# A one-core diffusion step: ScalarE's inverse copies ahead of the next pair's work, two product orders, key transposes in one block, and a token-major tail

### What does this kernel compute?

```python
def rwkv_scan(r, w, k, v, kk, a, S0):
    def step(S, inp):
        r_t, w_t, k_t, v_t, kk_t, a_t = inp
        S = (S * w_t[:, :, None, :]
             - jnp.einsum('bhvk,bhk->bhv', S, kk_t)[..., None] * (kk_t * a_t)[:, :, None, :]
             + v_t[..., None] * k_t[:, :, None, :])
        return S, jnp.einsum('bhvk,bhk->bhv', S, r_t)
...
    top_logit, top_idx = lax.top_k(logits, TOP_K)
    top_w = jax.nn.softmax(top_logit, axis=-1)
...
    for e in range(N_EXPERTS):
        out = out + combine[:, e:e + 1] * swiglu(hf, w_gu[e], w_down[e])
```

### Which lines change?

Four parts.

**The inverse copies first.** `doubled` is split in two: `turned_copies` holds the three T copies and `doubled` the three X (or Z) copies. At levels 4, 16 and 64 the T copies now stand ahead of work for the next pair that stood before them: the key square at level 4, e2 and the chunk ends at level 16 (e1 stays ahead), the gate at level 64. At levels 8 and 32 the order is the same. `decays` is split for this into `decays` (e1) and `growths` (e2), and `features` waits for e1 before R and Q and for e2 only before K.

**Opening products by quarter.** In `first_inverse` the four products of two units ran through the two quarters as 0, 1, 1, 0; they now run 0, 1, 0, 1. In level 64's `double` they ran 0, 0, 1, 1, and now 0, 1, 0, 1.

**Keys in one block.** The three KB pieces stand together right after V, ahead of all Q and MV.

**Token-major tail.** The lower of a token's two row numbers comes from an expert below the last, so that row is gathered while the last expert runs, weighted and gated by VectorE between that expert's products (`weigh_low`). After the experts TensorE turns x itself to token-major (40 transposes), VectorE adds the low rows to it (`base`), and then, for each chunk, weights and gates the high row (`weighed_high`), adds (`added`), ScalarE squares with a sum along the row and takes the root, and VectorE scales (`scaled`); the output is token-major. Ahead of the experts this costs two more small VectorE instructions that sort the row numbers, one TensorE transpose and a ScalarE copy of the gate, its store to DRAM and its spread over the partitions with the final norm's weights (three transfers on the ACT queue), and seven small VectorE instructions that swap the weights.

```diff
-PIECES = [(k, i) for i in range(3) for k in ("GK", "GB")] + [("V", 0)] + [(k, i) for i in range(3) for k in ("KB", "Q", "MV")]
+PIECES = [(k, i) for i in range(3) for k in ("GK", "GB")] + [("V", 0)] + [("KB", i) for i in range(3)] + [(k, i) for i in range(3) for k in ("Q", "MV")]
...
+                pool.wait_ge(yo_stored, 48 * NE)
+                for c in range(CH):
+                    pool.indirect_dma_start(hnt[:, c], None, A["rows"][0:(NE - 1) * CAP], rows(0, c),
...
-                        for h in range(2):
-                            ts = token(v, h)
+                        for ts in heads:
...
+                    if lv < 64:
...
+                            for r in range(2):
+                                v = PAIRS[i][r][k]
...
+                if i == 0:
+                    pe.wait_ge(ada_done, len(GROUPS))
+                    pe.transpose(PS[0:2 * KT, 3, 0:P], mods[:, 1, 5].rearrange("p kt s -> p (kt s)"), cst("ident")).then_inc(xg_t, 1)
...
+                        m = pe.transpose(turned_at(c, kt), x[:, kt, c * P:(c + 1) * P], cst("ident"))
...
                 prep_act.done(act.activation(T5, T6, ACT.Exp, scale=-DECAY), f"e1{d}")
+
+            def growths(j, d):
                 prep_act.done(act.activation(T6, T6, ACT.Exp, scale=DECAY), f"e2{d}")
...
+                turned_copies(j, 4)
+                if nxt:
                     key_square(j + 1)
                 doubled(j, 4)
                 if nxt:
                     rates(j + 1, "a")
+                turned_copies(j, 8)
                 doubled(j, 8)
                 if nxt:
                     key_rsqrt(j + 1)
                     decays(j + 1, 0)
+                turned_copies(j, 16)
+                if nxt:
+                    growths(j + 1, 0)
                     chunk_ends(j + 1, 0)
                 doubled(j, 16)
+                turned_copies(j, 32)
                 doubled(j, 32)
                 if nxt:
                     decays(j + 1, 1)
+                    growths(j + 1, 1)
                     chunk_ends(j + 1, 1)
+                turned_copies(j, 64)
+                if nxt:
                     gate(j + 1)
                 doubled(j, 64)
...
+                act.dma_start(A["ga2_s"], ga2_turned[0:2 * KT]).then_inc(rows_moved, 16)
...
+                act.wait_ge(rows_moved, 16)
+                act.dma_start(ga2_row.rearrange("p kt s n -> p (kt s n)"), A["ga2_s"].rearrange("a n -> (a n)").partition_broadcast(P)).then_inc(rows_moved, 16)
+                act.dma_start(gf_row, A["gf_row"].partition_broadcast(P)).then_inc(rows_moved, 16)
...
+                    act.activation(hn2[:, 0:2].rearrange("p a n -> p (a n)")[:, 0:D], out2[:, c], ACT.Square, accum_out=token_ms[:, c:c + 1]).then_inc(tok_steps, 1)
...
-                prep_act.wait(dve, f"e2{d}", j)
+                prep_act.wait(dve, f"e1{d}", j)
...
+                prep_act.wait(dve, f"e2{d}", j)
...
+            link(dve.tensor_tensor(ordered[:, 0], rows_f[:, 0], rows_f[:, 1], ALU.min))
+            link(dve.tensor_tensor(ordered[:, 1], rows_f[:, 0], rows_f[:, 1], ALU.max))
...
+                def weigh_low(c):
+                    if c == 0:
+                        dve.wait_ge(low_in, 16 * CH)
+                        dve.wait_ge(rows_moved, 48)
+                    dve.scalar_tensor_tensor(out=tiled(hnt[:, c]), in0=tiled(hnt[:, c]), scalar=p1[:, c:c + 1], in1=gate_row(c),
...
+                        if not after and 0 <= f - 5 < CH:
+                            weigh_low(f - 5)
...
+                    dve.tensor_tensor(hnt[:, c], turned_of(c), hnt[:, c], ALU.add).then_inc(outs_used, 1)
...
+                    dve.scalar_tensor_tensor(out=tiled(out2[:, c]), in0=tiled(out2[:, c]), scalar=p2[:, c:c + 1], in1=gate_row(c),
...
+                    dve.tensor_tensor(out2[:, c], out2[:, c], hnt[:, c], ALU.add).then_inc(summed, 1)
...
+                    dve.scalar_tensor_tensor(out=hnt[:, c], in0=out2[:, c], scalar=token_ms[:, c:c + 1], in1=gf_row,
...
+                for c in range(CH):
+                    base(c)
+                for c in range(CH + 2):
+                    if c < CH:
+                        weighed_high(c)
+                    if 0 < c <= CH:
+                        added(c - 1)
+                    if c > 1:
+                        scaled(c - 2)
```

More of the change, by code:

```diff
@@ L468, in build @@
         slots, place, where0 = r(CAP), r(CH, CAP), r(CH)
+        ga2_row, gf_row, ga2_turned = r(KT, 2, P), r(D), r(P)
+        ordered = r(2, CH)
+        pick, low_p, high_p, token_ms = (r(CH) for _ in range(4))
         rows_i = sb("rows_i", [P, 2 * CH + 1], mybir.dt.int32)
@@ L1289, in bonus @@
                 else:
-                    gram_act.wait(pe, "MV0", 0)
+                    gram_act.wait(pe, "KB2", 0)
                 prep_pe.done(two(6, rk_heads, T5), "bonus")
@@ L1624, in _ @@
                 norm(4)
+                pe.wait_ge(y_all, 1)
+                for c in range(CH):
+                    if c > 3:
+                        pe.wait_ge(y_ready, c - 3)
+                    for kt in range(KT):
+                        m = pe.transpose(turned_at(c, kt), hn2[:, kt, c * P:(c + 1) * P], cst("ident"))
+                    m.then_inc(outs_t, 1)
             with pe.Else():
@@ L1993, in _ @@
             decays(0, 0)
+            growths(0, 0)
             chunk_ends(0, 0)
             decays(0, 1)
+            growths(0, 1)
             chunk_ends(0, 1)
@@ L2856, in _ @@
                 i.then_inc(y_all, 1)
-                dve.wait_ge(y_all, 1)
-                dve.sem_inc(y_ready, CH)
+                for c in range(CH):
+                    dve.wait_ge(outs_t, c + 1)
+                    dve.tensor_copy(hnt[:, c], turned_of(c)).then_inc(y_ready, 1)
             with dve.Else():
@@ L2897, in added @@
-                def added(c):
-                    cols, s = slice(c * P, (c + 1) * P), int(c * P >= LAT)
-                    for half in range(2):
-                        dve.wait_ge(outs_t, 2 * c + half + 1)
-                        for t in range(4):
-                            kt = 4 * half + t
-                            i = dve.scalar_tensor_tensor(out=x[:, kt, cols], in0=out_bank(c, half)[:, t], scalar=mods[:, 1, 5, kt, s:s + 1],
-                                                         in1=x[:, kt, cols], op0=ALU.mult, op1=ALU.add)
-                        i.then_inc(outs_used, 1)
-                        dve.wait_ge(outs_used, 2 * c + half + 1)
-                        dve.sem_inc(x_done, 1)
@@ L2908, in _, with base @@
-                combined(0)
-                combined(1)
-                added(0)
-                combined(2)
-                added(1)
-                scaled(0)
-                combined(3)
-                added(2)
-                combined(4)
-                added(3)
-                scaled(1)
-                added(4)
-                for c in range(2, CH):
-                    scaled(c)
+                def base(c):
+                    dve.wait_ge(low_used, c + 1)
+                    dve.wait_ge(outs_t, c + 1)
+                    dve.tensor_tensor(hnt[:, c], turned_of(c), hnt[:, c], ALU.add).then_inc(outs_used, 1)
@@ new lines, in scaled @@
+                def scaled(c):
+                    dve.wait_ge(summed, c + 1)
+                    dve.wait_ge(tok_steps, 3 * c + 3)
+                    dve.scalar_tensor_tensor(out=hnt[:, c], in0=out2[:, c], scalar=token_ms[:, c:c + 1], in1=gf_row,
+                                             op0=ALU.mult, op1=ALU.mult).then_inc(y_ready, 1)
+                for c in range(CH):
+                    base(c)
[6 more added lines that the diff above has]
+                        scaled(c - 2)
```

125 lines of the change are left out of this document (58 added, 67 removed).

### What does the profiler show before the change?

How to read it: one execution, slowest core, us unless ns; L and a number is a source line. 1 busy time by engine, 2 the same in 40 slices (tenths; PEclk the granted TensorE clock), 3 DMA queues, 4 the chain that set the end, 5 groups by cost and what they waited for, 6 DMA issues and landing times.

```text
span 2670.0 us, 55500 instructions
## 1 busy us (share of the span) xinstructions
PE 2466.1 (92%) x24709; PEld 1881.7 (70%) x24709; DVE 1136.3 (43%) x2036; ACT 552.2 (21%) x1051; POOL 213.1 (8%) x142
## 2 busy tenths in 40 slices
PE   6999889999999989997888888889899999999995
PEld 3666566777776757755777776676789878987794
DVE  4534687544454366747555566537300000000004
ACT  3101222100010010015444545541201000000002
POOL 0000240000000000002222121220100000000001
PEclk9999999999999989998999999999999999999997
DMA  8640133312121213220000000003356565656554
GB/s 356 263 187 32 48 121 133 149 63 79 63 95 46 81 37 123 103 95 6 23 23 23 23 23 5 22 23 144 139 209 225 208 219 205 237 196 220 202 207 152
DMA packets 59008, 320.90 MB, mean 120 GB/s; under 512 B 8368, under 2 KB 17968, under 8 KB 28208
## 3 DMA queue, kind: packets, MB, share of 16 engines
q1 hardware_dynamic: 46304, 281.32, 29.3%
q10 hardware_dynamic: 9040, 19.67, 2.0%
q0 software_dynamic: 3456, 16.78, 1.6%
HBM read 288.38 MB, written 29.36 MB: 119 GB/s over the span
## 4 chain that ended last, share of the span: by engine, by line
PE 83%; DVE 8%; ACT 4%; issue 2%; DMA 2%; SPq 0%; POOL 0%; DVEq 0%; ACTq 0%; POOLq 0%
PE PS L992 36%; PE PS L1639 17%; PE PS L1663 6%; PE PS L1664 3%; PE PS L1254 2%; PE PS L1322 1%; PE PS L1379 1%; PE PS L1362 1%; PE PS L1349 1%; PE PS L955 1%; PE PS L1445 1%; PE PS L662 1%; DMA arena<-in_k 1%; ACT arena L1968 1%; PE PS L1268 1%
## 5 line engine op out<-in xcount | busy, mean ns | idle before, releaser
L992 PE MATMUL PS<-arena,ring 128*128 128x320 f32 x2680 | 743.7, 436 | 17.0 <-DVE arena L2597 11.9
L992 PEld LDWEIGHTS PS<-arena,ring 128*128 128x128 f32 x2680 | 510.1, 191 | 238.2 <-issue 17.4
L1639 PE MATMUL PS<-arena,ring 128*128 128x192 f32 x2816 | 461.4, 327 | 3.8 <-issue 3.8
L1639 PEld LDWEIGHTS PS<-arena,ring 128*128 128x128 f32 x2816 | 459.1, 191 | 6.7 <-issue 6.7
L2871 DVE TENSOR_TENSOR arena<-arena,PS 128x192 f32<-128x192 f32 x88 | 31.3, 356 | 435.6 <-ACT arena L2081 435.6
L1663 PE MATMUL PS<-ring,arena 128*128 128x512 f32 (+1 forms) x384 | 154.6, 559 | 0.0
L992 PE MATMUL PS<-arena 128*128 128x320 f32 x536 | 151.1, 432 | 0.0
L992 PEld LDWEIGHTS PS<-arena 128*128 128x128 f32 x536 | 101.9, 190 | 42.4
L1663 PEld LDWEIGHTS PS<-ring,arena 128*128 128x128 f32 x384 | 71.7, 190 | 73.6 <-issue 71.9
L2081 ACT ACTIVATE arena<-PS 128x192 f32<-128x192 f32 x88 | 29.1, 330 | 420.7 <-PE PS L1639 420.7
L2714 DVE TENSOR_TENSOR arena<-const,PS 128x512 f32<-128x512 f32 x144 | 79.0, 594 | 71.3 <-PE PS L1362 36.6
(11 more groups left out here) (352 smaller groups left out, 3152.0 us busy)
## 6 DMA issues: line engine op xcount, KB each, us to landing
ring<-in_k SPq DMA_DIRECT2D x145, 1024.0 KB, 4.9
arena<-in_k SPq DMA_DIRECT2D x47, 1024.0 KB, 11.2
ring<-in_exd SPq DMA_DIRECT2D x32, 1408.0 KB, 5.9
ring<-in_ffd SPq DMA_DIRECT2D x8, 1408.0 KB, 6.3
rkv_s<-arena ACTq DMA_DIRECT2D x24, 320.0 KB, 4.2
expert_rows<-arena POOLq DMA_DIRECT2D x4, 1536.0 KB, 10.4
x<-in_x SPq DMA_DIRECT2D x2, 2560.0 KB, 9.5
expert_rows<-arena ACTq DMA_DIRECT2D x8, 512.0 KB, 2.6
```

Source lines behind the costliest of these rows:

```text
L992: m = pe.matmul(out, lhs[:, k], rhs[:, k], start=k == 0, stop=k == count - 1)
L1639: m = pe.matmul(PS[:, k % 4, t * CAP:(t + 1) * CAP], w[:, kt, t * P:(t + 1) * P], xe[:, kt], start=kt == 0, stop=kt == KT - 1)
```

### How long did it take before?

| | |
|---|---|
| three runs | 2670.75, 2672.03 (median), 2676.92 us |
| the profiled execution | 2671.8 us; its span in the trace 2670.0 us |
| TensorE busy | 2466.1 us, 92% of the span |
| VectorE, ScalarE, GpSimd busy | 1136.3, 552.2, 213.1 us |
| chain that ended last | TensorE 83%, VectorE 8%, ScalarE 4%, transfers 2% |
| mean granted TensorE clock | 0.976 of full |

### What did the forecast say?

TensorE bounds the RWKV pairs (waiting for ScalarE's T copies) and the experts; a chain bounds the tail. Terms 14.7 + 0 + 0.5 - 0.6 + 16.2 = 30.8 us off 2671.8 gave 2641.0, range 2629 to 2651.

### What happened to the run time?

Faster: a run takes 1.7% less time than it did.

The changed kernel takes 2627.47 us (median of 4, 2626.35 to 2628.56), the kernel before 2674.48 (4 runs, 2670.75 to 2677.0): a ratio of 0.9828, 95% interval 0.9816 to 0.9839, and by that ratio 46 us less. The profiled execution took 2626.67 us for a span of 2624.9, 45.1 less than before.

What follows compares the result with a forecast made beforehand.

Steps and rivals of the forecast that it cites:

- Level 4: Inverse, T copies ahead of the key square: X copies and second rates end when they did; gain 0.2 us a pair.
- the terms of the copies: Inverse copies first at three levels: 2.1 us a pair, 14.7 us over seven pairs, ends 10.5 and 19.6.
- Level 16: Inverse, T copies start 0.73 us sooner, until VectorE's K and B products limit: gain 0.5 us a pair.
- level 64: Inverse, T copies directly follow the transposes, ahead of the gate: the whole wait of 1.4 us a pair gained.
- The clock: TensorE's half-clock openings: no longer falling, 12 us faster, 2629 (10%); falling in all eight, slower, 2653 (6%).
- Another number than six: Stated sign of being wrong: half-clock stretches of TensorE at other places or not six in number.
- the routing's loss: Ahead of the experts: two more VectorE instructions before the placement cost 0.5 us, the gate's transpose 0.1.
- The tail: After the experts: VectorE's 14 large instructions in a row set the length; gain 16.2 us, ends 13 and 18.5.
- Quarters: Product orders of the opening and last `double`: a record holds its quarter about 60 ns, so gain 0.
- the rival with 18 us: Both two-quarter product groups come near the four-quarter rate: 18 us over eight pairs, 2623; chance 4%.
- Keys: KB pieces in one block: gain 0 for seven pairs, 0.5 us once ahead of the first pair.
- The low rows under the last expert: Gathers and weighing during the last expert fit its room and idle gaps: cost 0, upper end 3 us.

Runs made afterwards that it cites:

- `one_tail`: The kernel before with the token-major tail alone, with its early gathers, routing and rows: 2653.60 us, ratio 0.9931.
- `change_again`: The changed kernel itself, run a second time: 2630.48 us, ratio 0.9842 to the kernel before.
- `warm_after`: The changed kernel with extra TensorE products on constants (fillers) in gaps ahead of the openings: 2626.73 us, ratio 0.9819 to the kernel before.
- `one_keys`: The kernel before with the key pieces in one block alone: 2669.81 us, ratio 0.9985.
- `warm_some`: The changed kernel with fillers in the seven pairs, and in the eighth two at the levels and one per scan step: 2627.18 us, ratio 0.9836.
- `warm_all`: The changed kernel with fillers in the seven pairs, and in the eighth three at the levels and four per scan step: 2627.69 us, ratio 0.9835.

### Why was the prediction wrong?

**Level 4** failed as a step: "the X copies, and the second pair of rates behind them, end when they did". The X copies were not the rates' only limiter; the rates' own product followed `double`, and the second rates ended 0.36 us sooner. 0.57 us a pair instead of 0.2: 2.6 us. Of the terms of the copies it is the one whose mechanism was wrong. **Level 16** and **level 64** were right in mechanism, 0.58 and 1.41 alone instead of 0.5 and 1.4; all copies together give 2.7 a pair (the three alone sum to 2.56), so what is above the forecast here is the other 1.7 us. Together the code's own gain in the pairs is 19.0 us, at the upper end of 10.5 to 19.6.

**The clock** was held equal in the sum and a rival otherwise, all or nothing. It did something between: what the pairs took beyond seven at full clock fell from 521.0 - 507.4 = 13.6 to 499.0 - 488.4 = 10.6 us, 3.0 us. The stops are 4.3 of the 13.6 and 3.8 of the 10.6, so by subtraction the clock cost 9.3 us before and 6.8 now. Half-clock time in the pairs went from 31.0 to 17.7 us, and most of that fall was worth little: of the 31.0 us, 10.6 had lain between V product and opening, where TensorE waits for copies anyway (the fourth pair's stage took 12.97 us with 3.0 at half clock, 12.28 at full), and 2.2 lie there now. Behind the openings, where the fifth pair of the change took 30.91 us to level 64's `double` with 3.3 at half and the fourth 29.32 with none, half-clock time was 20.4 us and is 15.4. What the pairs take beyond full clock differs between records of the same code in the pairs: 13.6 and 15.9 us with the old (`one_tail` the second), 10.6, 10.8, 11.0 and 6.8 with the new. All the new ones are below the old, but by how much is not settled. Why the clock falls less often with the new order stays open. The rival's 12 us for the whole was near the clock's 9.3, and its 10% was too small for an effect of part of it. "Another number than six" half-clock openings was a stated sign of being wrong, and the profiled record has five; the second record, `change_again`, has six again.

**Behind the eighth opening** I expected 0.6 us lost and 3.3 were gained. The records without fillers there go with the clock: with under 10 us at half clock in that stretch it takes 860.5 to 863.4 us, with 10 to 19 us 862.9 to 864.8, and `warm_after` 872.9 with 34. The change has 6.2 where before has 13.4. No run isolates it, so it is argued, not shown. The forecast 0.6 us of the routing's loss could not be seen.

**The tail** was right in mechanism: the rows above give 1.5 us from an earlier landing and 0.8 from the end, less 0.1 for VectorE's longer work, together the 2.2 that were missed; both stood in the text as the favourable end.

**Quarters** 0: right, alone and in the rows at equal clock; the rival with 18 us is out. A rule of the Trainium skill, "TensorE: Matmul & The Clock Gate", part 3, spoke for it, that a weight load overlaps only products in other rows; 2.48 us in either order don't show it at work here. Nor did the clock fall more often behind 20 transposes in a block, as part 4 of that page of the Trainium skill suggested: half clock in the pairs was 27.6 us in `one_keys`, against 31.0 and 34.1 in two records with the old order. **Keys**: 0 at equal clock was right (12.28 and 12.35 us), and the 0.5 us ahead of the first pair was 0.2 (11.54 to 11.35); the other 1.1 us ahead of the first opening are scatter, it begins anywhere from 1231.6 to 1236.2 in the records. The keys' 4 us timed were not in the sum. **The low rows under the last expert** at 0 was right. The gathers begin at 2515.88, the first row is weighed 18.5 us later without a wait for it, and the tiles keep their 5.2 us:

```profile
2515.88 1.06 POOL L923 DMA_INDIRECT arena<-expert_rows,rows_i  x1 [626.67 <-DMA expert_rows<-arena]
...
2534.38 1.29 DVE L2906 SCALAR_TENSOR_TENSOR arena<-arena 128x1024 f32<-128x1024 f32 x1
```

The sum of the miss in the span, 45.1 - 30.8 = 14.3 us, within 0.1: pairs 7.3 (levels 4.3, clock and stops 3.0), the stretch behind them 3.9, tail 2.2, ahead of the first opening 0.8.

### What carries over to other kernels?

When a step moves forward, check each input of the next step, not only the engine that seemed to hold it: the one that looked like the limiter (copies) may be level with another (a product) that moves along. If TensorE's clock falls in some repeats of a loop, any change of its gaps has a term of its own: compute it as the time beyond the repeat at full clock, give part of it to the forecast, and don't expect to win it back with idle work on the same engine; here no such kernel was faster. In a tail, look first for transfers that can be issued under the stage before.

### What was not expected of the hardware?

TensorE stops for 0.2 to 1.6 us inside groups of products with all operands there (marked issue), 4 us in seven pairs, and adding instructions moves these stops: with fillers they were 9.4 us in one kernel, and none or 0.2 in the three others (`warm_after`, `warm_some`; `warm_all`). No run shows what makes them. And the clock that was held up in seven pairs fell behind them, for 34 us in three stretches. The first began at 1761.2, in a pair without a next one's products, 2.2 us after this row's stop of 1.46 us (another of 1.36 had ended at 1745.8), where the unfilled kernel had run at 2.4 GHz:

```profile
1758.97 0.34 PE L1426 MATMUL PS<-arena 64*64 64x64 f32 x7 [1.46 <-issue]
```

That the stop brought the fall is not shown.
